# Value steps of an input projection placed between the transposes of its token tiles

## The edit

The four first value steps move to the head of the list. Each runs as soon as its own token tile is split, with the transposes of the next tile ahead of it; the transposes use PSUM banks 4 to 7 instead of 0 to 6, and the transpose of the vectors (convolution weights, biases, gains) comes after the fourth value step instead of before the first step. The load of the first weight chunk is issued after the second token tile's, the load of the second one after the fourth's, ahead of the small vectors; ScalarE and VectorE split the first chunk in the second round of their tile loop instead of in front of the fourth tile. The gates of the recurrence move from steps 1, 3, 6, 8 to 5, 7, 9, 11, and the splitting of chunks 3 to 12 moves two steps later.

```diff
--- before.py
+++ after.py
@@ -376,7 +376,7 @@
 
         FIRST = {"x": 0, "g": NC // 2, "q": NC, "k": NC + NH // 2, "v": NC + NH}
         NV = 2 * NT
-        STEPS = [("x", n) for n in range(NC)] + [("v", n) for n in range(NT)] + [("k", n) for n in range(NH)] \
+        STEPS = [("v", n) for n in range(NT)] + [("x", n) for n in range(NC)] + [("k", n) for n in range(NH)] \
             + [("g", n) for n in range(NC)] + [("q", n) for n in range(NH)] + [("v", n) for n in range(NT, NV)]
         CHUNK, LAST, COLS = [], [], []
         for kind, n in STEPS:
@@ -385,11 +385,11 @@
                 COLS.append(CC * (FIRST[kind] + n // each))
             CHUNK.append(len(COLS) - 1)
             LAST.append(n % each == each - 1)
-        AT_Q, AT_G = STEPS.index(("q", 0)), STEPS.index(("g", 0))
-
-        GATES = {1: 0, 3: 1, 6: 2, 8: 3}
-
-        SPLIT = {0: 2, 2: 3, 4: 4, 6: 5, 8: 6, 10: 7, 12: 8, 14: 9, 16: 10, 18: 11, 20: 12}
+        AT_X, AT_Q, AT_G = STEPS.index(("x", 0)), STEPS.index(("q", 0)), STEPS.index(("g", 0))
+
+        GATES = {5: 0, 7: 1, 9: 2, 11: 3}
+
+        SPLIT = {0: 2, 4: 3, 6: 4, 8: 5, 10: 6, 12: 7, 14: 8, 16: 9, 18: 10, 20: 11, 22: 12}
         NA = NH * NT
 
         def head_of(s):
@@ -438,11 +438,18 @@
 
         @block.sync
         def _(sp):
+            def load_pre(n):
+                w, col = (w_in, COLS[n]) if n < N_IN else (w_out, CC * (n - N_IN))
+                sp.dma_start(columns(raw[n % RAW]), w[0].rearrange("(k p) n -> p k n", p=P)[:, :, col:col + CC])\
+                    .then_inc(raw_loaded[n % RAW], 16)
+
             for t in range(NT):
                 sp.dma_start(xres[:, t, :], x[0, P * t:P * t + P, :]).then_inc(x_loaded[t], 16)
                 if t == 0:
                     sp.dma_start(gain[:], norm1_g.broadcast_to([P, D])).then_inc(gain_loaded, 16)
-
+                if t == 1:
+                    load_pre(0)
+            load_pre(1)
 
             sp.wait_ge(vec_zero, 1)
             sp.dma_start(vec_rows[V_CW:V_CW + 16, :], conv_w[0].rearrange("j (c p) -> (j c) p", p=P))\
@@ -455,16 +462,13 @@
             sp.dma_start(vec_rows[V_SG:V_SG + 1, :], subln_g).then_inc(vecs_loaded, 16)
             sp.dma_start(vec_rows[V_RB:V_RB + 1, 0:E], router_b).then_inc(vecs_loaded, 16)
 
-            for n in range(PRE):
+            for k, v in enumerate((lambda_q1, lambda_k1, lambda_q2, lambda_k2)):
+                sp.dma_start(lam4[:, k, :], v.broadcast_to([P, HD])).then_inc(lam_loaded, 16)
+            for n in range(2, PRE):
                 if n >= RAW:
 
                     sp.wait_ge(chunk_used, n - RAW + 1)
-                w, col = (w_in, COLS[n]) if n < N_IN else (w_out, CC * (n - N_IN))
-                sp.dma_start(columns(raw[n % RAW]), w[0].rearrange("(k p) n -> p k n", p=P)[:, :, col:col + CC])\
-                    .then_inc(raw_loaded[n % RAW], 16)
-                if n == 0:
-                    for k, v in enumerate((lambda_q1, lambda_k1, lambda_q2, lambda_k2)):
-                        sp.dma_start(lam4[:, k, :], v.broadcast_to([P, HD])).then_inc(lam_loaded, 16)
+                load_pre(n)
 
             def load_chunk(chunk, c, e):
                 w, rows, col = (w1, 2 * (c % 4), D * (c // 4)) if c < W1C else (w2, 2 * (c - W1C), 0)
@@ -724,7 +728,7 @@
                 for g in range(2):
                     sc.wait_ge(xt_ps, 2 * t + g + 1)
                     sc.activation(ht_hi[:, 4 * g:4 * g + 4, P * t:P * t + P],
-                                  acc[:, (2 * t + g) % 7, :].rearrange("p (k n) -> p k n", k=4),
+                                  acc[:, 4 + (2 * t + g) % 4, :].rearrange("p (k n) -> p k n", k=4),
                                   ACT.Copy).then_inc(ht_hi_ready, 1)
 
             sc.wait_ge(ident_ready, 1)
@@ -735,7 +739,8 @@
                      small[:, TMP:TMP + 1]).then_inc(rstd1, 1)
                 if t >= 1:
                     ht_hi_tile(t - 1)
-            hi_part(pre_chunk(0))
+                if t == 1:
+                    hi_part(pre_chunk(0))
             ht_hi_tile(NT - 1)
             hi_part(pre_chunk(1))
 
@@ -1003,7 +1008,7 @@
                 for g in range(2):
                     dst = (slice(None), slice(4 * g, 4 * g + 4), slice(P * t, P * t + P))
                     dve.wait_ge(ht_hi_ready, 2 * t + g + 1)
-                    dve.tensor_tensor(ht_lo[dst], acc[:, (2 * t + g) % 7, :].rearrange("p (k n) -> p k n", k=4),
+                    dve.tensor_tensor(ht_lo[dst], acc[:, 4 + (2 * t + g) % 4, :].rearrange("p (k n) -> p k n", k=4),
                                       ht_hi[dst].bitcast(F32), ALU.subtract).then_inc(ht_lo_ready, 1)
 
             dve.wait_ge(gain_loaded, 16)
@@ -1015,7 +1020,8 @@
                                          ALU.mult, ALU.mult).then_inc(xs_ready, 1)
                 if t >= 1:
                     ht_lo_tile(t - 1)
-            lo_part(pre_chunk(0))
+                if t == 1:
+                    lo_part(pre_chunk(0))
             ht_lo_tile(NT - 1)
             lo_part(pre_chunk(1))
 
@@ -1058,7 +1064,7 @@
 
             def conv(c):
 
-                wait_z(dve, c)
+                wait_z(dve, AT_X + c)
                 y, z = h_rnn[:, c, :], acc[:, c % 4, :]
 
                 def tap(j):
@@ -1361,17 +1367,19 @@
 
 
             pe.wait_ge(ident_ready, 1)
-            for t in range(NT):
+            def turn_x(t):
                 pe.wait_ge(xs_ready, t + 1)
                 for g in range(2):
-                    if 2 * t + g >= 7:
-                        pe.wait_ge(ht_lo_ready, 2 * t + g - 6)
+                    if 2 * t + g >= 4:
+                        pe.wait_ge(ht_lo_ready, 2 * t + g - 3)
                     for k in range(4):
-                        ins = pe.transpose(acc[:, (2 * t + g) % 7, P * k:P * k + P],
+                        ins = pe.transpose(acc[:, 4 + (2 * t + g) % 4, P * k:P * k + P],
                                            xs[t % 2][:, P * (4 * g + k):P * (4 * g + k) + P], ident[:])
                     ins.then_inc(xt_ps, 1)
-            pe.wait_ge(vecs_loaded, 16 * 9)
-            pe.transpose(acc[:, 7, 0:64], vec_rows, ident[0:64, 0:64]).then_inc(vec_t, 1)
+
+            def turn_vecs():
+                pe.wait_ge(vecs_loaded, 16 * 9)
+                pe.transpose(acc[:, 7, 0:64], vec_rows, ident[0:64, 0:64]).then_inc(vec_t, 1)
 
 
             def z_step(s):
@@ -1379,8 +1387,8 @@
                 chunk = pre_chunk(CHUNK[s])
                 if s == 0 or LAST[s - 1]:
                     wait_split(chunk)
-                if s == 0:
-                    pe.wait_ge(ht_lo_ready, 2 * NT)
+                if s < NT:
+                    pe.wait_ge(ht_lo_ready, 2 * s + 2)
                 if s >= 4:
                     wait_z_read(pe, s - 4)
                 for k in range(KD):
@@ -1428,7 +1436,12 @@
                     ins = pe.matmul(dst[:, w - P:w], ident_bf[:], causal[:], start=False, stop=True)
                 ins.then_inc(sc_ready, 1)
 
+            turn_x(0)
             for s in range(len(STEPS)):
+                if s + 1 < NT:
+                    turn_x(s + 1)
+                if s == AT_X:
+                    turn_vecs()
                 z_step(s)
                 if s in GATES:
                     lru_gate(GATES[s])
```

## The computation

```python
# x: (1, 512, 1024) f32; w_in: (1024, 2560); 32 experts, top 4
h = rms_norm(x, norm1_g[l])
z = h @ w_in[l]
xr, gr, q, k, v = jnp.split(z, splits, axis=-1)     # five parts, 512 columns each
xr = causal_depthwise_conv(xr, conv_w[l], conv_b[l])
y_rnn = rg_lru(xr, ...) * jax.nn.gelu(gr, approximate=True)
q, k = per-head rms_norm of q and k
o = diff_attention(q, k, v, lam)
y_attn = rms_norm(o, subln_g[l]) * (1.0 - lam_init)
x = x + jnp.concatenate([y_rnn, y_attn], axis=-1) @ w_out[l]
x = x + moe_ffn(rms_norm(x, norm2_g[l]), ...)
```

## Where the time went without the edit

| | |
|---|---|
| median of 3 runs | 1464.78 us (1462.93 to 1465.81) |
| the profiled execution | 1465.94 us, span 1464.3 us |
| TensorE busy | 1401.1 us, 96% of the span |
| VectorE, ScalarE, GpSimd busy | 85%, 69%, 25% |
| first slice of the page (36.6 us) | TensorE 5 tenths busy, 290 GB/s moved |
| slices 2 to 5 | TensorE 9, 9, 9, 8 tenths busy |

### One profiled run, no edit

One profiled execution on the slowest core, in us unless ns is written; L12 is line 12 of the kernel. 1 busy time (PEld: TensorE's weight loads), 2 busy tenths in 40 slices (PEclk: granted clock), 3 DMA queues, 4 the chain that ended last, 5 costly groups with the idle time before them and its releaser, 6 DMA issues.

```text
span 1464.3 us, 20510 instructions
## 1 busy us (share of the span) xinstructions
PE 1401.1 (96%) x6711; PEld 1129.2 (77%) x6775; DVE 1251.8 (85%) x1030; ACT 1010.8 (69%) x851; POOL 364.3 (25%) x423
## 2 busy tenths in 40 slices
PE   5999899599999999999999999999999999999995
PEld 4778679278888888888888888888888888888884
DVE  6745653789999999999999999999999999999993
ACT  5765661367777777777777777777777777777772
POOL 6000010222323222222222222223222223222222
PEclk9999999799999999999999999999999999999998
DMA  9222003699999999999999999999999999999971
GB/s 290 88 86 87 30 16 119 223 346 353 367 356 367 360 365 367 367 361 357 365 370 367 361 365 361 375 356 358 367 366 361 360 363 371 357 370 366 369 264 16
DMA packets 132851, 443.55 MB, mean 303 GB/s; under 512 B 13880, under 2 KB 28249, under 8 KB 132828
## 3 DMA queue, kind: packets, MB, share of 16 engines
q1 hardware_dynamic: 120380, 420.13, 77.7%
q0 software_dynamic: 11152, 18.40, 5.3%
q10 hardware_dynamic: 1296, 4.72, 0.8%
HBM read 439.65 MB, written 21.89 MB: 315 GB/s over the span
## 4 chain that ended last, share of the span: by engine, by line
PE 89%; ACT 4%; DVE 3%; issue 1%; DMA 1%; SPq 1%; POOL 0%; POOLq 0%; ACTq 0%; DVEq 0%
PE acc L363 27%; PE acc L365 27%; PE acc L364 27%; PE acc L1560 2%; PE acc L1567 2%; PE acc L1604 2%; DMA raw<-in_w_in 1%; ACT hi L709 1%; PE acc L1426 1%; ACT prob L837 1%; PE acc L1412 0%; DVE lo L999 0%; DVE small L1129 0%; ACT L766 0%; PE acc L1515 0%
## 5 line engine op out<-in xcount | busy, mean ns | idle before, releaser
L999 DVE TENSOR_TENSOR lo<-raw,hi 128x2048 fp32r<-128x2048 f32 x398 | 908.4, 2290 | 74.3 <-ACT hi L709 74.1
L709 ACT ACTIVATE hi<-raw 128x2048 fp32r<-128x2048 f32 x398 | 763.2, 1919 | 291.4 <-PE acc L365 286.1
L363 PE MATMUL acc<-hi,xt_hi 128*128 128x512 f32 x1024 | 423.0, 413 | 1.3 <-DVE lo L999 1.3
L365 PE MATMUL acc<-hi,xt_lo 128*128 128x512 f32 x1024 | 401.3, 392 | 0.0
L364 PE MATMUL acc<-lo,xt_hi 128*128 128x512 f32 x1024 | 401.1, 392 | 0.0
L363 PEld LDWEIGHTS acc<-hi,xt_hi 128*128 128x128 f32 x1024 | 192.9, 188 | 45.9 <-DVE lo L999 2.2
L365 PEld LDWEIGHTS acc<-hi,xt_lo 128*128 128x128 f32 x1024 | 192.5, 188 | 44.2
L364 PEld LDWEIGHTS acc<-lo,xt_hi 128*128 128x128 f32 x1024 | 193.0, 188 | 37.8
L363 PE MATMUL acc<-hi,at_hi 128*128 128x512 f32 x512 | 206.2, 403 | 0.0
L364 PE MATMUL acc<-lo,at_hi 128*128 128x512 f32 x512 | 202.0, 394 | 0.0
L365 PE MATMUL acc<-hi,at_lo 128*128 128x512 f32 x512 | 201.1, 393 | 0.0
(11 more groups left out here) (263 smaller groups left out, 1463.6 us busy)
## 6 DMA issues: line engine op xcount, KB each, us to landing
raw<-in_w SPq DMA_DIRECT2D x384, 1024.0 KB, 7.3
raw<-in_w_in SPq DMA_DIRECT2D x10, 1024.0 KB, 10.8
raw<-in_w_out SPq DMA_DIRECT2D x4, 1024.0 KB, 5.0
xres<-in_x SPq DMA_DIRECT2D x4, 512.0 KB, 7.7
h_rows<-h ACTq DMA_DIRECT2D x4, 512.0 KB, 2.8
out<-xres ACTq DMA_DIRECT2D x4, 512.0 KB, 9.5
xg<-h_rows,tok_idx POOLq DMA_INDIRECT x34, 6.8
b1row<-b_parts POOLq DMA_DIRECT2D x33, 12.0 KB, 5.2
```

The lines of the kernel that those rows point to most:

```text
L363: pe.matmul(out_ap, weights[0], moving[0], start=first, stop=False)
L365: return pe.matmul(out_ap, weights[1], moving[0], start=False, stop=last)
L709: sc.activation(hi[s][:], raw[slot][:], ACT.Copy).then_inc(hi_ready, 1)
L999: dve.tensor_tensor(lo[slot][:], raw[slot][:], hi[s][:].bitcast(F32), ALU.subtract).then_inc(lo_vec, 1)
```

## Forecast, written ahead of the run

TensorE was taken to bound the projection stage: first conv-channel step at 37.4 us against 38.8, 1.4 us earlier, perhaps 0.5 more from vanishing ScalarE waits. Forecast 1463.1 us, 80% between 1459.8 and 1467.3.

## Timing with the edit

The edit hardly moved the run time (+0.48%).

| | before | after |
|---|---|---|
| median | 1464.78 us | 1472.24 us (1470.99 to 1473.39) |
| ratio | | 1.0048, 95% interval 1.0036 to 1.0059 |
| span of the profiled execution | 1464.3 us | 1470.6 us |

A forecast was written before the change was run, and what follows sets the result against it.

The forecast's parts named there:

- the end moves as TensorE's projection work moves: Whole kernel: TensorE is busy almost without a gap from its first projection matmul, so the kernel's end moves about as much.
- the first value step starts near 17.5 us: Start of TensorE's projection: first weights near 13 us, then a conversion of 1.91 us and a subtraction of 2.3 us.
- The first weights were to land near 13 us: Load queue at the start: weights ahead of 1 MB of tokens, at 290 GB/s, land near 13 us instead of 18.11.
- The work up to the first x step: TensorE at the start: four value steps, two transpose groups and the vectors' transpose, done at 35.2 us.
- The first value step ran at half clock as said: First value step on TensorE: about 4.7 us at the slow pace, where a value step otherwise costs 2.9 us.
- the two later groups of transposes: Between the value steps on TensorE: two transpose groups taking 3.9 us together.
- The new wait for the first value copy: Before the first conv-channel step: ScalarE's bank-freeing copy stands behind the setup exponentials, so that step starts near 37.4 us.
- the x steps behind it would run at full pace: Conv-channel steps after the new wait: 512-column matmuls at 0.23 us each; the slow pace there was left to the counter-case.
- the forecast gain of 1.4 us: First conv-channel step: near 37.4 us, against 38.8 us for the same work before, so 1.4 us earlier net.
- later waits on ScalarE would vanish: After the start of the projection: TensorE's later waits on ScalarE vanish, for perhaps 0.5 us more gain.
- its strongest counter-case: TensorE slow in the 2.2 us wait or between steps, gates make ScalarE 2 to 3 us late: 1468.5 us; slower 0.17.

## Review

### Why the prediction was wrong

The forecast was 1463.1 us, 1.7 us faster; the kernel took 1472.24 us, outside the range.

The main cause is the place of the gates of the recurrence (its sigmoids and exponentials, which ScalarE makes). The change moves the last two from steps 6 and 8 to 9 and 11, among the key steps, where ScalarE also has the heads' squares, their reciprocal roots and the chunk splits. It comes 3.26 us late to the first gelu (104.36 us against 101.10), the gelu chain of 25 us hands that on, and TensorE, which before met the first query square just as it was ready, waits 3.83 us for it and then runs for some us at half clock. With this move alone, and nothing else changed, the kernel before went from 1465.60 to 1470.98 us, ratio 1.0034 (1.0023 to 1.0046), with the same wait of 3.83 us. That is 5.0 of the 7.0 us. The other 2.0 agree with two smaller terms: against that kernel the new start brings the last key head's matmul 1.1 us later (98.65 us against 97.54), and the first wait for exponentials is 1.05 us longer. Placing the first value copy ahead of its setup wait gained 4.5 us, more than the 3.2 us of gates at steps 5, 6, 8 and 10; but most of those 4.5 are what the early start should have gained, not a loss against the kernel before.

Point by point:

- That the end moves as TensorE's projection work moves was right. The last query head's matmul is 5.5 us later, the first exponential wait adds 1.05, and the span is 6.3 us longer. It isn't so for every shift: with the changed kernel's gates at steps 5, 6, 8 and 10, TensorE was 3.6 us earlier at that matmul and only 1.7 at the output projection, as its clock fell to 0.50 in attention.
- That the first value step starts near 17.5 us was 2.2 us off; it started at 19.70. The first weights were to land near 13 us, by the mean rate of 290 GB/s; ScalarE could begin on them at 15.41, 2.7 us earlier than before and not 5. Why they came no sooner isn't shown.
- The work up to the first x step was forecast at 17.7 us and took 16.0 (19.70 to 35.74, the end of the vectors' transpose). The first value step ran at half clock as said, 5.3 us against 4.7, but the two later groups of transposes took 1.05 us and not 1.97, since the clock was up by then.
- The new wait for the first value copy was forecast at 2.2 us and was 2.61. That the x steps behind it would run at full pace failed: nine matmuls from 38.35 to 42.06 us took 3.7 us where 0.23 us each makes 2.1, and the granted clock was 0.53. With the copy placed ahead of the setup wait there was no wait and the clock stayed at 1.00 in that place; that edit was worth 4.5 us by the ratios. So the forecast gain of 1.4 us failed: the early start was spent at once, and the last key head's matmul stood at 98.65 us against 98.78.
- That later waits on ScalarE would vanish, for 0.5 us, is the step that failed most. The wait for the first query square was 3.83 us instead, with 1.6 us of slow matmuls behind it. The prediction put gate lateness and half clock into its strongest counter-case at 2 to 3 us and 1468.5 us in all. The way was the right one, the size and the chance (0.17 for slower) were too small. It never held ScalarE's chain against TensorE's at the place where they meet: the trace of the kernel before has 126.23 us for the square's start, 0.58 for its length and 126.87 for the matmul that needs it. That is 0.06 us behind the square's end, and with the change, where TensorE did wait, it was 0.05. So any lateness of ScalarE there was a wait of TensorE.
- Not seen at all was the split of the last weight chunk (number 12), moved from step 20 to 22. VectorE's subtraction (157.87 us, 2.29 long) now stands in front of the first reductions of attention's scores, and the first wait for exponentials is 1.67 us and not 0.62. Moving it one step earlier brought that wait back to 0.62, but the whole kernel was not measurably faster for it (1472.28 us): the 0.9 us won were lost again in the routing stage, where eight transposes took 1.78 us and not 1.09.

Two readings go with pages of the Trainium skill. TensorE's clock fell after both waits, to 0.53 (38.40 to 42.00 us) and 0.60 (131 to 135 us) of full, and 512-column matmuls stood 0.43 us apart and not 0.23. In 40 to 42 us alone it was 0.50, and in 42 to 50 us 1.00. The Trainium skill, "TensorE: Matmul & The Clock Gate", Part 1, says that the gate knows two levels, 1.2 and 2.4 GHz, and takes the lower one after idleness; the trace agrees, as 0.50 of full is the lower level, and the windows with 0.53 and 0.60 reach into stretches at 1.00. The query square started at 130.08 us, although TensorE had ended the step that it reads, and the step behind that one as well, by 126.9. In front of it stood the fourth gelu's last copy (129.54), which waited 1.48 us for VectorE. The Trainium skill, the same page, in its table of specifications, calls ScalarE's queue a strict first-in, first-out one; the trace agrees.

With the gates at steps 5, 6, 8, 10, the first value copy ahead of the setup wait, and the split of chunk 12 one step earlier, the new order took 1463.25 us, ratio 0.9985 (0.9976 to 0.9994): the new order is worth about 2 us once it is not spent in these waits. Without the split's move the two other edits gave 1465.65 us, ratio 1.0000 (0.9991 to 1.0010).

### What to carry to other kernels

When steps of the bottleneck engine are reordered, the work of the other engines that is hung on step numbers moves too: read, for each of them, how much slack it has at its next meeting with the bottleneck, here practically none, before counting any gain. Where a stage is moved ahead, look for the first buffer that it must get back, and put the copy that frees it ahead of waits that have nothing to do with it. A wait of 2.6 to 3.8 us in dense matmul work was paid for again here, with another 1.4 to 1.6 us, as the matmuls behind it ran at half clock.

### What the runs showed that was not expected

- A wait of 2.61 us took the clock down (granted 0.53 behind it) at the start. The 1.76 us wait at the last key head in the changed kernel with its gates moved to steps 5, 6, 8 and 10 left no such mark: from that matmul to the first query head's took 28.3 us (100.47 to 128.75), against 28.1 us (98.78 to 126.87) in the kernel before, which had no wait there. But in the same trace the 1.67 us wait for the first exponentials was followed by a granted clock of 0.50 (160 to 163 us), and the same wait of 1.67 us in the changed kernel by 1.00. So the length of a single wait doesn't tell here whether the clock falls.
- With the last chunk's split one step earlier, a gain of 0.9 us ahead of the routing stage, at about 263 us, vanished in it, as eight transposes took 1.78 us instead of 1.09 at a granted clock of 0.68 instead of 0.95. Whether such a shift costs or helps on average wasn't tried.
